# Three early weight blocks stored row by row, freed row by row, and narrower key columns in the near scores

### Which function is being tuned?

```python
def hgrn2_mixer(h, w_in, lower_bound, gn_gain, w_out):
    proj = h @ w_in                                  # h = rmsnorm(x)
    q_raw, f_raw, i_raw, gate = jnp.split(proj, 4, axis=-1)
    ...
    b = jnp.cumsum(log_f, axis=3)                    # within a chunk of 64
    ref = b[:, :, :, ::A_SUB, :]                     # A_SUB = 16, 4 parts of a chunk
    q_hat = q.reshape(sub_shape) * jnp.exp(b.reshape(sub_shape) - ref[:, :, :, :, None, :])
    keep = jnp.asarray(pos[None, :] < (starts[:, None] + A_SUB))
    expo = jnp.where(keep[:, :, None], ref[:, :, :, :, None, :] - b[:, :, :, None, :, :], 0.0)
    k_hat = k[:, :, :, None] * jnp.exp(expo)
    scores = jnp.einsum('bhnisd,bhnicd->bhnisc', q_hat, k_hat)
    scores = jnp.where(causal, scores, 0.0)
    o_intra = jnp.einsum('bhnisc,bhncv->bhnisv', scores, v)
    ...
```

### What does the change do?

It has five parts. The three early blocks have a DRAM copy of their own, laid out feature row by feature row, and lie so in SBUF too (1536 B for each partition and row, 512 B before). A count of rows used frees the split slots under them one at a time, so that the split of g of head 0 moves ahead of the lower bound, with its low part on VectorE and not on GpSimd. TensorE waits only where a row or a tile is new. It has 15 warm-up products and not 19. In the near scores only the 16, 32, 48 or 64 key columns that exist are loaded, and the clearing of the key tile is dropped. On ScalarE the key copy of head 0 comes before the gate logarithms of head 1.

```diff
-WARM_UP_FIRST = 19
+WARM_UP_FIRST = 15
...
+    raw_early = sb("raw_early", [P, KB, EARLY_BLOCKS, P], F32, offset=raw_at)
+    hi_early = sb("hi_early", [P, KB, EARLY_BLOCKS, P], F32R, offset=w_at)
+    lo_early = sb("lo_early", [P, KB, EARLY_BLOCKS, P], F32R, offset=w_at + SPLIT_SLOTS * KB * P * 4)
...
     def slot_free(n):
-        return n - SPLIT_SLOTS + 1 if n < BLK_OUT_A + SPLIT_SLOTS else BLK_OUT_A
+        if n < BLK_OUT_A + SPLIT_SLOTS:
+            i = n - SPLIT_SLOTS
+            if i < EARLY_BLOCKS - 1:
+                return S.rows_used, -(-(i + 1) * KB // EARLY_BLOCKS)
+            return S.block_used, max(i + 1, EARLY_BLOCKS)
+        return S.block_used, BLK_OUT_A
...
     def col_blocks(n):
+        if n < EARLY_BLOCKS:
+            return hi_early[:, :, n], lo_early[:, :, n]
         hi, lo = split_slot(n)
         return hi.rearrange("p (k m) -> p k m", k=KB), lo.rearrange("p (k m) -> p k m", k=KB)
 
-    def row_columns(g):
+    def rows_of(g):
         first, end = ROW_GROUPS[g]
-        return slice(first * P, end * P)
+        return slice(first, end)
...
-                c = row_columns(g)
-                sp.dma_start(raw[:, 0:EARLY_BLOCKS, c], weights[0:EARLY_BLOCKS, :, c].rearrange("n p c -> p n c"))\
-                    .then_inc(rows_loaded[g], 16)
+                sp.dma_start(raw_early[:, rows_of(g)], early_rows[:, rows_of(g)]).then_inc(rows_loaded[g], 16)
...
-            pool.memset(k_near[:], 0.0).then_inc(S.buffers_set, 1)
...
-            for n in POOL_BLOCKS:
-                low(n)
...
                     for i in range(NSUB):
-                        pe.matmul(score_ps[rows, c + i * SUB:c + (i + 1) * SUB], k_near[:, i, n],
+                        keys = SUB * (i + 1)
+                        pe.matmul(score_ps[rows.start:rows.start + keys, c + i * SUB:c + (i + 1) * SUB],
+                                  k_near[:, i, n, 0:keys],
                                   q_near[:, n * CHUNK + i * SUB:n * CHUNK + (i + 1) * SUB], start=True, stop=True)
...
-                pe.wait_ge(S.rows_lo if w_part else S.rows_hi, group_of(k) + 1)
-                pe.wait_ge(S.x_lo if v_part else S.x_hi, parts_of_x(k, half))
+                if n == 0 and not v_part and half == 0 and k == ROW_GROUPS[group_of(k)][0]:
+                    pe.wait_ge(S.rows_lo if w_part else S.rows_hi, group_of(k) + 1)
+                if n == 0 and not w_part and (half == 0 or k < HALVED_ROWS):
+                    pe.wait_ge(S.x_lo if v_part else S.x_hi, parts_of_x(k, half))
...
-                        early_pass(k, n, half, v_part, w_part)
+                        last = early_pass(k, n, half, v_part, w_part)
+                last.then_inc(S.rows_used, 1)
...
             high(EARLY_BLOCKS)
+            high(EARLY_BLOCKS + 1)
...
-            high(BLK["g", 0])
             high(BLK["i", 1])
...
             high(BLK["g", 1])
+            keys_by_token(0)
             gate_logs(1)
-            keys_by_token(0)
...
             low(BLK["q", 0])
+            low(BLK["g", 0])
...
+    blocks = shared["weights"]
+    early_rows = np.ascontiguousarray(blocks[0:EARLY_BLOCKS].reshape(EARLY_BLOCKS, P, KB, P).transpose(1, 2, 0, 3))
```

More of the change, by code:

```diff
@@ L76 @@
 LATE_SPLIT = [*range(BLK_G, BLK_OUT_B + 8)]
[L79 to L85, removed]
 Z_B = 0
@@ L96, with build @@
 COLS = ("pre_a", "post_a", "pre_b", "lb", "a_norm")
-def build(nc, x_t, x_own, weights, columns, sinks, gain_a_row, gain_last_row, identity, causal, alibi, out):
+def build(nc, x_t, x_own, early_rows, weights, columns, sinks, gain_a_row, gain_last_row, identity, causal, alibi, out):
     at = [(nc.sbuf_base + 31) // 32 * 32]
@@ L263, in build @@
         bound_exped bound_step
-        rows_hi rows_lo x_hi x_lo x_squared x_summed x_mean rms_logged rstd_ready
-        w_hi_ready w_lo_dve w_lo_pool late_hi_ready late_lo_ready block_used
+        rows_hi rows_lo rows_used x_hi x_lo x_squared x_summed x_mean rms_logged rstd_ready
+        w_hi_ready w_lo_ready late_hi_ready late_lo_ready block_used
         f_taken v_taken low_copied q_taken g_taken qg_scaled
@@ L345, in low_ready @@
             return S.rows_lo, len(ROW_GROUPS)
-        if low_on_vector(n):
-            return S.w_lo_dve, DVE_BLOCKS.index(n) + 1
-        return S.w_lo_pool, POOL_BLOCKS.index(n) + 1
+        return S.w_lo_ready, n - EARLY_BLOCKS + 1
     def used(*block):
@@ L545, in local_scores @@
                     pe.wait_ge(S.rstd_ready, 1)
-                    pe.wait_ge(S.buffers_set, 3)
                 else:
@@ L941, in high @@
                 if n >= SPLIT_SLOTS:
-                    act.wait_ge(S.block_used, slot_free(n))
+                    act.wait_ge(*slot_free(n))
                 a.copy(split_slot(n)[0], raw[:, n % RAW_SLOTS]).then_inc(S.w_hi_ready, 1)
@@ L962, in rows_high @@
                 act.wait_ge(rows_loaded[g], 16)
-                c = row_columns(g)
-                a.copy(w_hi[:, 0:EARLY_BLOCKS, c], raw[:, 0:EARLY_BLOCKS, c]).then_inc(S.rows_hi, 1)
+                a.copy(hi_early[:, rows_of(g)], raw_early[:, rows_of(g)]).then_inc(S.rows_hi, 1)
             for k in range(KB):
@@ L1286, in low @@
                 hi, lo = split_slot(n)
-                v.tensor_tensor(lo, raw[:, n % RAW_SLOTS], hi.bitcast(F32), ALU.subtract).then_inc(S.w_lo_dve, 1)
+                v.tensor_tensor(lo, raw[:, n % RAW_SLOTS], hi.bitcast(F32), ALU.subtract).then_inc(S.w_lo_ready, 1)
             def sum_squares(k):
@@ L1301, in rows_low @@
                 dve.wait_ge(S.rows_hi, g + 1)
-                c = row_columns(g)
-                v.tensor_tensor(w_lo[:, 0:EARLY_BLOCKS, c], raw[:, 0:EARLY_BLOCKS, c],
-                                w_hi[:, 0:EARLY_BLOCKS, c].bitcast(F32), ALU.subtract).then_inc(S.rows_lo, 1)
+                v.tensor_tensor(lo_early[:, rows_of(g)], raw_early[:, rows_of(g)],
+                                hi_early[:, rows_of(g)].bitcast(F32), ALU.subtract).then_inc(S.rows_lo, 1)
             for k in range(KB):
@@ L1334, in _ @@
             dve.wait_ge(S.cols_set, 6)
-            dve.wait_ge(S.buffers_set, 4)
+            dve.wait_ge(S.buffers_set, 3)
             dve.wait_ge(S.mask_loaded, 16)
@@ L1809 @@
     }
-    per_core = [{"x_t": core_tokens(x[0], c), "x_own": np.ascontiguousarray(x[0, c * OWN:(c + 1) * OWN]), **shared, "alibi": alibi[c]} for c in range(NCORES)]
+    blocks = shared["weights"]
+    early_rows = np.ascontiguousarray(blocks[0:EARLY_BLOCKS].reshape(EARLY_BLOCKS, P, KB, P).transpose(1, 2, 0, 3))
+    per_core = [{"x_t": core_tokens(x[0], c), "x_own": np.ascontiguousarray(x[0, c * OWN:(c + 1) * OWN]),
+                 "early_rows": early_rows, **shared, "alibi": alibi[c]} for c in range(NCORES)]
     nc = bass.Bass("TRN2", target_bir_lowering=False)
@@ L1815 @@
     out = nc.dram_tensor("out", (OWN, D), F32, kind="ExternalOutput").ap()
-    build(nc, handles["x_t"], handles["x_own"], handles["weights"], handles["columns"], handles["sinks"],
+    build(nc, handles["x_t"], handles["x_own"], handles["early_rows"], handles["weights"], handles["columns"], handles["sinks"],
           handles["gain_a"], handles["gain_last"],
```

### Where does the old version spend its time?

The page is one execution under the profiler, slowest core; times in us unless marked ns, Lnnn a source line. Parts: engine busy times, 40 slices in busy tenths (PEclk is TensorE's granted clock), DMA queues, the critical chain, the costliest instruction groups (busy, mean ns, idle before and its releaser), DMA issues.

```text
span 362.5 us, 6427 instructions; the slowest of 8 cores (361.9 to 362.5 us)
## 1 busy us (share of the span) xinstructions
PE 351.2 (97%) x2054; PEld 290.3 (80%) x2054; DVE 253.6 (70%) x484; ACT 203.2 (56%) x322; POOL 9.3 (3%) x17
## 2 busy tenths in 40 slices
PE   8999999899999999999999999999999989999993
PEld 8777788788898888888888988898787865587672
DVE  2588699878695795577658557877459646887553
ACT  3677567638526725462654348364365348766742
POOL 2100130000000000000000000000000010000000
PEclk9999999999999999999999999999999999999999
DMA  6997173301311310132123013223307999940001
GB/s 130 308 303 261 59 177 143 118 9 52 116 61 59 118 58 2 58 116 61 57 63 113 3 59 118 58 59 116 117 3 211 323 317 348 336 149 2 2 0 58
DMA packets 13455, 42.74 MB, mean 118 GB/s; under 512 B 1280, under 2 KB 3216, under 8 KB 13296
## 3 DMA queue, kind: packets, MB, share of 16 engines
q1 hardware_dynamic: 12672, 39.35, 34.2%
q0 software_dynamic: 752, 2.99, 2.8%
HBM read 41.81 MB, written 0.52 MB: 117 GB/s over the span
## 4 chain that ended last, share of the span: by engine, by line
PE 87%; DVE 6%; issue 4%; ACT 2%; DVEq 1%; POOL 0%; ACTq 0%; POOLq 0%
PE ps L477 15%; PE ps L479 14%; PE ps L478 14%; PE ps L584 9%; PE ps L501 6%; PE ps L534 4%; PE ps L769 4%; PE ps L502 3%; PE ps L552 2%; PE ps L577 2%; PE ps L524 1%; PE ps L805 1%; PE ps L488 1%; PE ps L562 1%; PE ps L857 1%
## 5 line engine op out<-in xcount | busy, mean ns | idle before, releaser
L477 PE MATMUL ps<-h,w_hi 128*128 128x512 f32 x208 | 83.3, 400 | 0.0
L479 PE MATMUL ps<-h,w_lo 128*128 128x512 f32 x208 | 81.2, 390 | 0.0
L478 PE MATMUL ps<-h,w_hi 128*128 128x512 f32 x208 | 81.0, 390 | 0.0
L479 PEld LDWEIGHTS ps<-h,w_lo 128*128 128x128 f32 x208 | 39.0, 188 | 8.4
L477 PEld LDWEIGHTS ps<-h,w_hi 128*128 128x128 f32 x208 | 39.1, 188 | 7.7
L478 PEld LDWEIGHTS ps<-h,w_hi 128*128 128x128 f32 x208 | 39.1, 188 | 7.3
L1287 DVE TENSOR_TENSOR w_lo<-raw,w_hi 128x1024 fp32r<-128x1024 f32 x32 | 38.5, 1220 | 3.0 <-ACT w_hi L943 2.8
L501 PE MATMUL ps<-h,w_hi 128*128 128x384 f32 x128 | 38.7, 369 | 0.2 <-issue 0.2
L943 ACT CAST w_hi<-raw 128x1024 fp32r<-128x1024 f32 x33 | 34.2, 1041 | 1.2 <-PE ps L479 1.2
L502 PE MATMUL ps<-h,w_lo 128*128 128x192 f32 x128 | 32.1, 251 | 0.0
L584 PE MATMUL ps<-h,w_hi 128*128 128x512 f32 x96 | 24.8, 400 | 0.0
(11 more groups left out here) (261 smaller groups left out, 658.6 us busy)
## 6 DMA issues: line engine op xcount, KB each, us to landing
raw<-weights SPq DMA_DIRECT2D x37, 512.0 KB, 4.2
w_q<-weights SPq DMA_DIRECT2D x4, 1024.0 KB, 11.5
x_raw<-x_t SPq DMA_DIRECT2D x6, 512.0 KB, 11.1
raw<-weights SPq DMA_DIRECT2D x1, 2048.0 KB, 11.8
w_gate_late<-weights SPq DMA_DIRECT2D x1, 2048.0 KB, 21.5
w_out<-weights SPq DMA_DIRECT2D x1, 2048.0 KB, 28.0
w_q<-weights SPq DMA_DIRECT2D x1, 2048.0 KB, 14.5
raw<-weights SPq DMA_DIRECT2D x3, 384.0 KB, 10.1
```

The lines of the kernel that those rows point to most:

```text
L477: pe.matmul(dst, w[0], v[0], start=start, stop=False)
L478: pe.matmul(dst, w[0], v[1], start=False, stop=False)
L479: return pe.matmul(dst, w[1], v[0], start=False, stop=stop)
```

### How long did it take before?

| | |
|---|---|
| time, median of 3 runs | 365.23 us (365.0 to 365.26) |
| time of the profiled execution | 364.07 us |
| its span, slowest core (core 3) | 362.5 us |
| TensorE busy | 351.2 us, 97% |
| VectorE busy | 253.6 us, 70% |
| ScalarE busy | 203.2 us, 56% |
| DMA, mean | 118 GB/s |
| share of the last chain on TensorE | 87% |

### Faster or slower?

Run time went up by 0.74%.

| | before | after |
|---|---|---|
| time, median | 365.23 us | 368.16 us |
| ratio of the times | | 1.0074 (95% interval 1.0057 to 1.0091) |
| time of the profiled execution | 364.07 us | 367.83 us |
| spans of the 8 cores in it | 361.9 to 362.5 us | 365.2 to 366.3 us |
| TensorE busy, slowest core | 351.2 us | 352.9 us |

The change makes the kernel slower. TensorE has fewer instructions and yet is busy for 1.7 us longer.

The account below looks back on a forecast made before the run. The prediction took TensorE to bound the kernel nearly everywhere. Start 1.0, first head 0.9 and near scores 1.5 us summed to 3.4 us, so 361.8 us from 365.23, with a range of 359.6 to 363.8 us.

Parts of the forecast that it names:

- Near scores: Each head's near scores on TensorE: narrower key columns give 1.5 us in all, half of a possible 3.0 us.
- The step that failed: Near scores, 42 ns an instruction: 3.0 us gained if pace follows the columns, nothing if fixed; half taken, 1.5 us.
- The strongest way to the other side: Early chain late, TensorE waiting 2 us or more, score pace fixed: 366.0 us; slower overall had a chance of 0.05.
- Start: Start of the kernel: shorter warm-up and x landing somewhat earlier bring the first product about 1.0 us forward.
- The four warm-up products less: TensorE's warm-up at the start: four fewer matmuls take away 8 records, 1.5 us.
- The first product: TensorE's first product after warm-up: about 1.0 us earlier, with x somewhat earlier thanks to 1536 B pieces.
- the waits dropped in the product stage: Product stage after warm-up: TensorE shows no wait there, pace stays 0.24 us a matmul, so dropping waits is worth little.
- the 1.2 us of VectorE ahead of the lower bound: Early vector chain: the low part moved off GpSimd adds about 1.2 us of VectorE work ahead of the lower bound.
- First head: First head: key copy ahead of the gate logarithms returns about 0.9 us of TensorE's 1.02 us wait.
- the forecast's premise: Nearly everywhere, TensorE busy for 97% of the span: every microsecond out of its stream or waits moves the end.

Follow-up runs that it names:

- the last two runs: Changed kernel with near scores sorted by width, plus ScalarE's old order (ratio 0.9904) or the low part of g of head 0 later on VectorE (0.9957).

### Why was the prediction wrong?

The forecast was 361.8 us, a gain of 3.4 us; the measured ratio of 1.0074 is a loss of 2.7 us.

**Near scores: forecast 1.5 us gained, measured 0.46 us a head lost. This is the main cause of the slowdown.** The near scores of a head are 12 small products in three chunks, and the change loads only the 16, 32, 48 or 64 key columns that exist in place of 64. The step that failed reads "If the pace follows them, 0.38 us a head, 3.0 us in all; if it is fixed, nothing". It took the mean pace of equal 64-column loads (24 in 1.01 us, 42 ns each) and let only the number of columns count, so that the worst case was no gain. In the changed order the widths go 16, 32, 48, 64 three times over. At each of the five steps between up to 32 and more than 32 columns the next load starts 140 to 170 ns after the one before it, where it would otherwise be 30 to 60 ns, and none overlaps. A head took 1.47 us.

The runs leave no other place for the loss:

- full width put back alone brought the ratio from 1.0074 to 0.998;
- the narrow columns put alone into the kernel before gave 1.0087;
- widths of only 32 and 64, unsorted, gave 1.0094 and 1.61 us a head;
- the narrow products sorted by width took 0.76 us a head and gave 0.9943.

The 42 ns were themselves a mean of two paces: about 58 ns where the loads of one chunk follow each other, and about 30 ns where those of neighbouring chunks seem to run side by side. The steps end that too. An estimate from these distances: five steps at 0.11 us more than the usual distance are 0.54 us, the loads no longer side by side about 0.3 us, and the missing columns give 0.38 us back, which comes near the 0.46 us measured. The share of each is not isolated by a run.

Of the 3.7 us in 8 heads about 3.2 us reach the end. From the second head's scores to the eighth's every core takes 190.7 us before and 193.5 us after, 0.455 us a head more, and 189.2 us with the widths sorted. The eighth head adds its own 0.46 us behind that. The changed kernel with and without full width differ by about as much, 3.4 us (1.0074 less 0.998). In the first head the longer scores cost nothing, as something else bounds it (below). The gain that the forecast hoped for exists, 0.25 us a head, but only with the widths together. The strongest way to the other side named in the forecast was another one, a late early chain, and put its scores at a fixed pace.

**Start: forecast 1.0 us gained, 0.2 us kept.** Three terms went astray. The four warm-up products less took away 1.1 us and not 1.5. The first product did not come earlier (7.76 to 8.95 us over the cores, 7.88 to 8.72 before), as x arrives no sooner with the 1536 B pieces (ScalarE takes its first half tile at 6.89 to 8.09 us, at 7.02 to 7.85 before), and the time turned into a wait for x of 0.35 to 1.9 us (0 to 1.17 before). The forecast also read the first product's start as 8.52 us, the end of the warm-up in the last chain; the timeline has it at 8.27. It said that the waits dropped in the product stage are worth little; but 12 products take 2.88 us where they took about 3.0, and the mean is reached about 1.2 us earlier (median of the cores 36.05 against 37.24 us). The waits and the layout changed together, and no run tells which of them did it. Then the 1.2 us of VectorE ahead of the lower bound (the low part of block g of head 0, moved there from GpSimd), which the forecast named but did not charge, took 1.0 us of this back: seven of eight cores wait 0.8 us for the first scaled features, and one 0.3 us. With that low part behind the lower bound the wait was gone on all cores, and the distance from the mean was again 7.2 us. So the first scaled projection starts at 44.27 us (median) where it started at 44.46.

**First head: forecast 0.9 us gained, about 0.8 us lost.** The wait for the keys did go (0.47 to 0.49 us on seven cores before, 1.02 on the slowest one, from which the forecast took its price). But the key copy first has to wait for TensorE's turn of the keys, and ScalarE stood idle for 1.28 us before it; the gate logarithms of head 1 start at 62.91 and not at 61.00 us. What follows is late with them: on every core TensorE waits about 0.63 us for the value copy at 84 us, and, when the scores take 1.01 us or less, 0.3 to 0.5 us more for the squares at 77 us. From the first scaled projection to the second head's scores it takes 48.1 to 48.2 us on every core with the early copy, however long the first head's scores are, and 47.3 us on seven cores before. With the old order of ScalarE and sorted scores it was 46.5 to 47.4 us, both waits were absent, and the ratio was 0.9904; with the changed order on the same chip it was 0.9957, in a run that had the low part later too. Here the forecast's premise failed that every microsecond taken out of TensorE's stream or of a wait moves the end: ScalarE's late work set the time of this stretch.

The rest of the change together, without the scores, came to 0.998 (0.9963 to 0.9998): about 0.7 us, which the profiled executions do not show, where the forecast gave 1.9 us to start and first head. What the forecast had right is that TensorE bounds the kernel from the second head on: there the scores' loss comes through in full.

### What carries over to other kernels?

When small products of different widths follow each other on TensorE, sort them so that those of up to 32 columns stand together and those of more than 32 stand together; look at the start of each weight load in very narrow windows, since a group of 24 records hides the steps between them. An average load price says nothing about a mixed order: here the 42 ns of equal loads were a mean of 58 and about 30 ns. And where an operation is moved ahead to end one wait, ask what it waits for itself: if its input is not there yet, its whole engine stands still, and the wait comes back at what was behind it. The distance between two starts on the bounding engine, over all cores, shows that better than the idle times one by one.

### What did the runs show of the hardware?

- At a step of the weight columns between up to 32 and more than 32 the next load starts 140 ns after the one before it going up (32 to 48 and 32 to 64 alike) and about 170 ns going down (64 to 16), where loads within 16 to 32 columns follow by 15 to 30 ns and within 48 to 64 by 40 to 60 ns. The Trainium skill, page TensorEngine Tiling (Array Packing), section Tiling Modes, says that switching mode drains the engine. The trace agrees, as no load overlaps the one before at a step, and the step takes about 110 ns more than the usual distance.
- Float32 loads of 64 columns follow each other by about 58 ns within a chunk and by about 30 ns where chunks that write to different halves of the output rows meet, with up to five loads running at once. A head's 24 records took 1.01 us at 64 columns and 0.76 us at 40 on average, sorted, one step included.
- A VectorE operation of 192 columns took 1.17 us in the kernel before (45.11 to 46.28), where GpSimd worked on a low part from 43.75 to 46.16, and 0.25 us with that part moved away. That GpSimd held it up is the likely reading; no run isolates it.
- On the chip of the last two runs, cores 6 and 7 had a granted clock of 0.98 over the span and 0.86 to 0.89 between 20 and 38 us. The kernel before took 367.39 us there and 365.25 us on the other chip.
